# Second limit moved forward on VectorE, row scaling moved behind the second exponential on ScalarE, in an eight-core decoder layer

**Profile.** One profiled execution on the slowest core, in us unless ns is written; L12 is line 12 of the kernel. 1 busy time (PEld: TensorE's weight loads), 2 busy tenths in 40 slices (PEclk: granted clock), 3 DMA queues, 4 the chain that ended last, 5 costly groups with the idle time before them and its releaser, 6 DMA issues.

```text
span 672.6 us, 14033 instructions; the slowest of 8 cores (669.7 to 673.2 us)
## 1 busy us (share of the span) xinstructions
PE 594.9 (88%) x4107; PEld 302.8 (45%) x4180; DVE 515.1 (77%) x1428; ACT 341.9 (51%) x559; POOL 341.8 (51%) x228
## 2 busy tenths in 40 slices
PE   0048999999999999999999899999999999999971
PEld 0024454444444445544454454454544554555440
DVE  1012888598889878899987489886978898789997
ACT  0023258356546745545585357566545665455540
POOL 4010442266376676655683056644654565456674
PEclk9999999999999999999999799999999999999996
DMA  8999999781764349327648856832633322222232
GB/s 142 206 184 178 219 188 221 198 268 49 171 188 126 93 122 146 81 82 223 181 102 258 284 157 126 227 100 73 210 103 101 88 86 88 87 87 87 80 87 110
DMA packets 68546, 97.68 MB, mean 145 GB/s; under 512 B 44056, under 2 KB 50392, under 8 KB 66040
## 3 DMA queue, kind: packets, MB, share of 16 engines
q1 hardware_dynamic: 61480, 81.58, 42.6%
q0 software_dynamic: 6992, 15.21, 14.7%
HBM read 79.99 MB, written 24.38 MB: 155 GB/s over the span
## 4 chain that ended last, share of the span: by engine, by line
PE 66%; DVE 16%; DMA 8%; issue 6%; ACT 1%; POOL 1%; DVEq 1%; another core or an unknown queue 0%; POOLq 0%; SPq 0%; ACTq 0%
PE ps L365 31%; PE ps L431 11%; PE ps L386 9%; DMA cch<-wada 5%; PE ps L408 4%; PE ps L464 2%; PE ps L416 2%; DVE rA L1127 2%; DVE Sst L1309 1%; DVE rc L1165 1%; DVE scr L1146 1%; PE ps L497 1%; DVE Eb L1231 1%; DVE mixed L1226 1%; DVE ot L1189 1%
## 5 line engine op out<-in xcount | busy, mean ns | idle before, releaser
L1490 POOL TENSOR_TENSOR scr<-scr,smalls_s 128x4 f32<-128x4 f32 x33 | 33.8, 1023 | 166.9 <-DVE scr L1156 157.1
L431 PE MATMUL ps<-wog,mixT 128*128 128x512 bf16 x509 | 115.4, 379 | 0.8 <-DVE sg L1141 0.7
L1474 POOL TENSOR_TENSOR ot<-ot,lnb_bc 128x1024 f32<-128x1024 f32 x30 | 71.2, 2374 | 38.8 <-DVE ot L1189 38.0
L1496 POOL TENSOR_TENSOR qkr<-rA,rB 128x1024 bf16<-128x1024 f32 x29 | 74.4, 2565 | 16.8 <-DVE rB L1135 13.1
L431 PEld LDWEIGHTS ps<-wog,mixT 128*128 128x128 bf16 x512 | 49.8, 98 | 60.6 <-issue 1.1
L1469 POOL TENSOR_TENSOR ot<-ot,lnw_bc 128x1024 f32<-128x1024 f32 x30 | 71.1, 2371 | 4.3 <-DVE sld L1189 2.3
L365 PE MATMUL ps<-wsb_vr,hT 128*128 128x512 bf16 x229 | 56.5, 389 | 1.2 <-DVE Sst L1309 1.0
L365 PE MATMUL ps<-wsb_gr,hT 128*128 128x512 bf16 x230 | 54.5, 379 | 0.2
L386 PE MATMUL ps<-hT,wsb_q 128*128 128x512 bf16 x213 | 51.3, 386 | 3.5 <-DVE hT L1291 3.0
L867 ACT COPY qkrT<-ps 128x1024 bf16<-128x1024 bf16 x33 | 33.4, 1013 | 40.8 <-PE ps L416 40.8
L365 PE MATMUL ps<-wsb_qr,hT 128*128 128x512 bf16 x218 | 51.9, 380 | 2.2 <-issue 2.1
(11 more groups left out here) (205 smaller groups left out, 1192.5 us busy)
## 6 DMA issues: line engine op xcount, KB each, us to landing
xT_s<-xT SPq DMA_DIRECT2D x8, 2048.0 KB, 12.0
xt<-xp SPq DMA_DIRECT2D x32, 512.0 KB, 4.7
yp<-ot SPq DMA_DIRECT2D x29, 512.0 KB, 3.0
tabt<-tabs SPq DMA_DIRECT2D x29, 128.0 KB, 4.6
wog<-wada POOLq DMA_DIRECT2D x3, 1024.0 KB, 23.3
sld<-wada POOLq DMA_DIRECT2D x2, 1024.0 KB, 42.4
sld<-srT SPq DMA_DIRECT2D x8, 256.0 KB, 6.4
xT_s<-srT SPq DMA_DIRECT2D x8, 256.0 KB, 6.3
```

The source lines that it names most:

```text
L431: ins = e.matmul(bank(bk + nh), mixT[:, u % 2, kc, :], wog[:, kc, nh * 512:(nh + 1) * 512], start=kc == 0, stop=kc == 7)
L1474: e.tensor_tensor(o, o, lnb_bc[:], ALU.add).then_inc(p_yout, 1)
L1490: e.tensor_tensor(rstd, vpe, smalls[:, 16:20], ALU.pow).then_inc(p_rstd, 1)
L1496: e.tensor_tensor(qkr(u).rearrange("p h d -> p (h d)"), rA[:], rB[:], ALU.add).then_inc(p_qk, 1)
```

**Timings so far.**

- median of three executions (lowest to highest): 677.02 (676.47 to 679.18)
- profiled execution: time, span of its slowest core: 675.6, 673.2
- busy, share of the span: PE, DVE, ACT, POOL: 88%, 77%, 51%, 51%
- stretch 430 to 450: PE, DVE, ACT, POOL busy of 20.00: 19.84, 15.94, 11.88, 11.79
- stretch 630 to 650: PE, DVE, ACT, POOL busy of 20.00: 18.23, 18.77, 11.04, 11.84
- granted TensorE clock in both stretches: 1.00

**Reference program.**

```
cond = silu(c) @ w_ada + b_ada;  shift, scale, gate = split(cond)
h = x * (1 + scale) + shift
q_a, k_a, v_a, g_a, q_r, k_r, v_r, g_r = split(h @ w_in)
o_a = window attention(q_a, k_a, v_a)          # keys of this tile and of the one before, sinks
o_r, S = retention(rot(q_r), rot(k_r), v_r, S) # chunks of 128, state carried on
mixed = concat(o_a * silu(g_a), groupnorm(o_r) * silu(g_r))
x = layernorm(alpha * x + gate * (mixed @ w_out)) * ln_w + ln_b
```

**Change tried.** On VectorE, `limit_prompt("p")`, the limit of the neighbour tile's keys, goes from behind the rotation to behind `group_stats`, and `group_centre` goes from ahead of the rotation to behind it. On ScalarE, the second exponential goes ahead of `scale_out`, and where a slot has a part of `modulate`, the first part goes ahead of `scale_groups`. The four one-column values of the row normalisation (`vpl`, `rsl`, `ngm`, `shl`) get two buffers each, and the waits that guarded the single ones move back by one tile.

```diff
-    vpl = scr[:, 74:75]
...
+    vpl = [scr[:, 78:79], scr[:, 79:80]]
...
         def scale_out(u):
             e.wait_ge(v_lnc, at(u))
             e.wait_ge(p_rsl, at(u))
-            e.activation(out=shl, in_=ngm, func=AF.Copy, scale=rsl).then_inc(a_shl, 1)
+            e.activation(out=shl[u % 2], in_=ngm[u % 2], func=AF.Copy, scale=rsl[u % 2]).then_inc(a_shl, 1)
...
                 e.activation(out=Eb[:, 0, :], in_=banks(4), func=AF.Exp, scale=0.125).then_inc(a_Ec, 1)
-                if EARLY < u < U - 1:
-                    scale_out(u - 3 if u <= EARLY + 2 else u - 2)
                 if n > 0:
                     e.wait_ge(t_Sp, with_prev(u))
                     e.activation(out=Eb[:, 1, :], in_=banks(4 if nxt else 0), func=AF.Exp, scale=0.125).then_inc(a_Ep, 1)
+                if EARLY < u < U - 1:
+                    scale_out(u - 3 if u <= EARLY + 2 else u - 2)
...
+                parts = HSLOT.get(u, [])
+                for g, k0, k1 in parts[:1]:
+                    modulate(g, k0, k1)
                 scale_groups(u)
                 if u == EARLY + 2:
                     scale_out(u - 2)
-                parts = HSLOT.get(u, [])
-                for g, k0, k1 in parts[:1]:
-                    modulate(g, k0, k1)
...
-            if u > 0:
-                e.wait_ge(p_rsl, u)
-            e.tensor_scalar(vpl, mv_ln[:, 1:2], LN_EPS, None, ALU.add).then_inc(v_vpl, 1)
+            if u > 1:
+                e.wait_ge(p_rsl, u - 1)
+            e.tensor_scalar(vpl[u % 2], mv_ln[:, 1:2], LN_EPS, None, ALU.add).then_inc(v_vpl, 1)
...
                     group_stats(u)
-                    group_centre(u)
+                    if n > 0:
+                        e.wait_ge(a_Ep, with_prev(u))
+                        limit_prompt("p")
                     rotate_cos(u + 1)
                     rotate_sin(u + 1)
-                if n > 0 and nxt:
-                    e.wait_ge(a_Ep, with_prev(u))
-                    limit_prompt("p")
+                    group_centre(u)
...
         def row_rstd(u):
             e.wait_ge(v_vpl, at(u))
-            if u > 0:
-                e.wait_ge(a_on, u)
-            e.tensor_tensor(rsl, vpl, smalls[:, 16:17], ALU.pow).then_inc(p_rsl, 1)
+            if u > 1:
+                e.wait_ge(a_on, u - 1)
+            e.tensor_tensor(rsl[u % 2], vpl[u % 2], smalls[:, 16:17], ALU.pow).then_inc(p_rsl, 1)
```

More of the change, by code:

```diff
@@ L192, in build_program @@
     mv_ln = scr[:, 72:74]
-    vpl = scr[:, 74:75]
-    rsl = scr[:, 75:76]
-    ngm = scr[:, 76:77]
-    shl = scr[:, 77:78]
+    vpl = [scr[:, 78:79], scr[:, 79:80]]
+    rsl = [scr[:, 80:81], scr[:, 81:82]]
+    ngm = [scr[:, 82:83], scr[:, 83:84]]
+    shl = [scr[:, 84:85], scr[:, 85:86]]
     hTg = [hT[:, k, :].rearrange("p (c t) -> p c t", c=8) for k in range(2)]
@@ L885, in scale_out @@
             e.wait_ge(p_rsl, at(u))
-            e.activation(out=shl, in_=ngm, func=AF.Copy, scale=rsl).then_inc(a_shl, 1)
+            e.activation(out=shl[u % 2], in_=ngm[u % 2], func=AF.Copy, scale=rsl[u % 2]).then_inc(a_shl, 1)
             e.wait_ge(a_shl, at(u))
-            e.activation(out=o_rows(u), in_=o_rows(u), func=AF.Identity, bias=shl, scale=rsl).then_inc(a_on, 1)
+            e.activation(out=o_rows(u), in_=o_rows(u), func=AF.Identity, bias=shl[u % 2], scale=rsl[u % 2]).then_inc(a_on, 1)
         def fold_group_weight(k):
@@ L1200, in row_moments @@
             after_steps()
-            if u > 0:
-                e.wait_ge(p_rsl, u)
-            e.tensor_scalar(vpl, mv_ln[:, 1:2], LN_EPS, None, ALU.add).then_inc(v_vpl, 1)
-            if u > 0:
-                e.wait_ge(a_shl, u)
-            e.tensor_scalar(ngm, mv_ln[:, 0:1], -1.0, None, ALU.mult).then_inc(v_lnc, 1)
+            if u > 1:
+                e.wait_ge(p_rsl, u - 1)
+            e.tensor_scalar(vpl[u % 2], mv_ln[:, 1:2], LN_EPS, None, ALU.add).then_inc(v_vpl, 1)
+            if u > 1:
+                e.wait_ge(a_shl, u - 1)
+            e.tensor_scalar(ngm[u % 2], mv_ln[:, 0:1], -1.0, None, ALU.mult).then_inc(v_lnc, 1)
         def row_stats(u):
@@ L1268, in finish_last @@
                 c = slice(nh * 512, (nh + 1) * 512)
-                e.scalar_tensor_tensor(o[:, c], o[:, c], rsl, lnb_bc[:, c], ALU.mult, ALU.add).then_inc(v_last, 1)
+                e.scalar_tensor_tensor(o[:, c], o[:, c], rsl[u % 2], lnb_bc[:, c], ALU.mult, ALU.add).then_inc(v_last, 1)
         e.wait_ge(a_ct, 1)
```

**Outcome.** New time over old: 1.0022, so close to no change.

The changed kernel took 678.92 us (median of 20 executions) beside 677.59 us for the kernel before in the same comparison: ratio 1.0022, 95% interval 1.0013 to 1.0030. It is slower by 0.22%, about 1.5 us.

What follows compares the result with a forecast made beforehand. TensorE was taken to bound the kernel, busy 19.84 of 20.00 us where the change acts. 677.0 + 11.2 (transposes' waits) - 3 (attention's waits) = 685, taken as 683.5 us because some slots are delayed less; range 676.5 to 689.

Steps and rivals of the forecast that it cites:

- the term for the new wait at the transposes: TensorE's transposes of the rotated sum would newly wait about 0.8 us in each of 14 slots, 11.2 us together.
- The chain through GpSimd: Slot 20: later row scaling on ScalarE starts GpSimd's weighting 1.5 us later; the rotated sum ends at 451.45 instead of 449.91.
- The wait of 0.8 us per slot: Slot 20: transposes started only 0.74 us after the sum was there, so its later end makes TensorE wait about 0.8 us.
- All 14 slots: The 0.8 us wait was expected in every slot whose transposes directly follow the first extra projection: 11.2 us.
- strongest counter-case: Late GroupNorm power already holds GpSimd's weighting in most slots, only attention waits vanish: about 673.5 us; faster by over 0.5%: 0.12.
- Elsewhere one more projection hides it: In slots other than those 14, one more projection on TensorE covers the late rotated sum, so no loss was counted.
- the swap of centring and rotation: On VectorE, the swap only moves work within that engine's slack; no time was counted for it.
- The second buffers remove waits that TensorE does not see: Double buffers for the row normalisation's small values remove only waits invisible to TensorE; no gain was counted.
- The gain at attention: TensorE's attention matmuls waited 4.1 us in 11 waits for the second limit; nearly all should go, counted as 3 us.

**Why the prediction had the direction right and the size wrong.**

It said 683.5 us, slower with 0.66; measured was 678.9 us, slower by 0.22%, 1.5 us where 6.5 were forecast. A slot is counted below from the first retention-score matmul of one tile to that of the next; there are 27 beside the sample slot. The step that failed is the term for the new wait at the transposes, 14 slots x 0.8 us = 11.2 us: it measured 0.37 to 0.43 us in seven slots, 2.7 us in all. That the direction came out right is in part luck. The 14 slots to which the prediction gave the whole loss are together only 0.50 us longer than before; the other thirteen, outside the sample slot, where it expected none, are 1.40 us longer.

**What makes it slower.** Two results now reach TensorE late, and the measured loss is what is left after gains elsewhere. The first: ScalarE scales the rows after the second exponential, GpSimd weights them 1.5 us later, and the rotated sum behind it in GpSimd's list comes 0.38 us too late for the transposes. With the row scaling alone put back, the seven slots that lost 0.37 to 0.43 us this way (2.7 us together) stood within 0.01 us at their old lengths; the kernel still took 679.53 us, because one other slot grew by 2.2 to 3.9 us. The second: VectorE, which now applies the second limit ahead of the rotation, stands idle for the second exponential ahead of the early limit, 13.1 us in 13 waits, and hands that on to the gating product that frees a PSUM bank for the ga projection. In slots without an extra projection ahead of the transposes the two lie side by side. Taking out the second alone, by moving the gating product's first half ahead of GroupNorm's centring, left these slots at 15.6 us and the transposes waiting; taking out the first alone left them at 15.63; with both out, slots 8, 25 and 29 fell to 15.22 us, their old length, and the kernel took 676.45 us, ratio 0.9983 to the kernel before. The gains that hid most of the loss are slot 6, 1.59 us shorter, and eight slots shorter by 0.11 to 0.55 us, seven of which had an attention wait for the second limit before.

**The chain through GpSimd: right in seven slots.** The prediction followed late scaling, late weighting, late sum, waiting transposes. In slot 20 the weighting was delayed by 1.53 us, forecast at 1.5, and the transposes waited in exactly the 14 slots that it named, but only in seven of them was this chain the cause.

**The wait of 0.8 us per slot: mis-sized, 0.38.** The step took the durations and gaps of before for the work behind the weighting. In the kernel before, VectorE's limit ran across the end of the weighting and the start of the rotated sum, which left 0.19 us idle and a sum of 2.58 us. With the limit gone from there, the gap vanished and the sum took 2.35, so in slot 20 it ended only 1.07 us later than before. The first transposing matmul had started 0.95 us behind the sum's end and now started 0.26 behind it, so 0.69 us of the delay was taken up, and the transposes began 0.38 us later.

**"All 14 slots": wrong as a sum.** 14 x 0.8 = 11.2 us was the term; measured were 2.7 us in 7 slots. In the other seven, which follow a slot in which VectorE had fallen behind or are early ones, the transposes had been late already: they began at 12.93 to 14.57 us of the slot before and begin at 12.97 to 13.72 now, against 12.60 in a slot with nothing late. In slot 26, which went from 19.01 to 19.05 us, attention had started 0.23 us late behind the limit and the rotated sum had ended at 12.68; now it ends at 12.72. There GroupNorm's power holds the weighting, which is the way that the prediction named as its strongest counter-case: the power came 1.04 us later in the slot than in slot 27, and now the early limit stretches it from 1.01 to 1.50 us besides. With ScalarE's row scaling put back, the weighting still started at 8.02 of that slot instead of 8.04, and the slot took 19.02 us. Adding a new wait to each slot and subtracting the old ones as one small total missed that both lie in the same slots.

**"Elsewhere one more projection hides it": wrong.** It does not hide the rotated sum: with the gating product out of the way the transposes waited for the sum there too. In the changed kernel the ga projection itself waits for the gating product, 4.4 us in 10 waits. Slots 8, 21, 25 and 29 lost 0.41 to 0.42 us each. The prediction called the swap of centring and rotation mere slack and did not follow its idle time to the gating product.

**"The second buffers remove waits that TensorE does not see": wrong for one slot.** In slot 6 of the kernel before, VectorE waited 1.5 us for the power that held the single buffer, and TensorE waited 1.3 us for VectorE's masked scores behind it. Slot 6 fell from 20.65 to 19.06 us, and stayed at 19.03 with ScalarE's row scaling put back. With VectorE's order put back it took 19.5 us, as long as its neighbours of the same kind in that kernel, and the wait did not return. So neither order removed it, which leaves the second buffers; they were not tried alone.

**The gain at attention: 3 us forecast,** and attention's waits for the second limit fell by 2.4 us, from 4.1 in 11 waits to 1.7 in 2. The removed ones lay in slots 4 to 7, 9, 14, 15, 18 and 19. Apart from slot 6, whose gain has another cause, all of these but 18 are shorter now, by 1.6 us together.

**What to carry to other kernels.**

Two results that reach a bounding engine at nearly the same time hide each other: undoing one changes nothing, so a slot's length must be tested with both taken out. A forecast of waits is made slot by slot, as new minus old in the same slot, never as a total of new waits less a total of old ones. Before moving a VectorE instruction with two SBUF inputs or a GpSimd instruction, look at which of the other engine's work lies at its new place: here the limit paid when it started 0.04 us behind the weighting, and the weighting paid when the limit had started 0.02 us earlier. A long wait of TensorE can cost more than itself: behind a wait of about 2.4 us for VectorE, five of eight cores fell to a granted clock of 0.5 for a while, and their slot took 1.5 to 1.7 us longer than that of the other three.

**What the hardware showed that was not expected.**

VectorE and GpSimd block each other, and the profile books the blocked time as busy, not as a wait. The limit (two bf16 SBUF inputs) took 0.69 us alone, 2.23 when it started 0.68 us into GpSimd's 2.35 us weighting, and 2.86 when it started 0.04 us behind it, in each case ending 0.54 to 0.56 us after the weighting. The residual (two f32 SBUF inputs) took 1.22 alone and 2.94 behind the weighting. The other way round, the weighting took 2.89 instead of 2.36 when the limit had started 0.02 us earlier, and GroupNorm's small power (128x4) took 1.50 instead of 1.01 when the limit had started 0.07 us earlier. The rotation reads PSUM and one SBUF table, and no such stretching was seen on it: its first part took 1.21 us in the kernel before with the weighting 0.12 us behind its start, and 1.22 us in the changed kernel, where the weighting began 0.95 us behind it.

The Trainium skill, SBUF — State Buffer, section "Who interferes with whom", says that a VectorE instruction with two SBUF inputs contends with a GpSimd instruction that reads SBUF, and that whichever issues first keeps the shared ports for the whole instruction. These runs agree in both directions, with the numbers above. Read onto the change, this is why ScalarE's half needs VectorE's: with ScalarE's half alone the weighting slid onto the limit, attention waited 15.8 us in 28 waits, and the kernel took 689.24 us.
